# Six token blocks per x tile in passes, and a new order of the vector and scalar work around heads 1, 5, 7 and 12 to 15, in an eight-core Hymba decoder layer

## The chip, the cores and the metric

The kernel runs on 8 cores of one Trainium2 chip (two dies of four cores). Each core handles every eighth prompt token as its own queries (128 of them, plus one sample token), and computes keys and values for all 1,041 tokens itself; the cores do not exchange data. The metric is the device time of the slowest core, in microseconds (us). A difference of 2% is about what a measurement of this kernel can tell.

## The reference, cut to what matters

```python
hp = rms_norm(xp, norm_attn)                      # 16 meta tokens + 1024 prompt tokens, D = 1024
q_sb, k_sb, v_sb, q_fx, k_fx, v_fx, lf = project(hp, w_in, b_forget, q_norm, k_norm)
o_sb, o_fx = prompt_mixers(q_sb, k_sb, v_sb, q_fx, k_fx, v_fx, lf)   # 8 + 8 heads of 64
xp = xp + merge(o_sb, o_fx, out_norm_sb, out_norm_fox, w_out)
xp = xp + mlp(xp, norm_mlp, w_up, w_down)         # squared ReLU, 4096 wide
...
# stick-breaking: a = exp(log_sigmoid(z) + sum of log_sigmoid(-z) over the later keys), strictly causal
# forgetting:     p = softmax(q.k/8 + C[t] - C[s]),  C = cumsum(log forget gate)
```

The same layer is computed for 8 sample tokens, one per core, against paged caches of 1,024 keys. The new keys, values and log gates are outputs too.

## The kernel before, in words

The program is written by hand, engine by engine, with semaphores; nothing schedules it. Every engine runs its own list in order, so a wait in the list holds back all that stands behind it. TensorE takes each projection in three passes (`three_passes`, L1199 on): operands are split in a high part and a low part, and high*high, high*low and low*high are summed. ScalarE makes the high parts, VectorE the low ones.

**Front.** The eight x tiles (128 features by 1,042 tokens) arrive one by one. `ACT_FRONT` and `DVE_FRONT` list what ScalarE and VectorE do: `hi`/`lo` split a tile (L693, L958), `square` and `add` build the sum of squares over features (L697, L964), `V` splits the first value weights (L582, L859). TensorE first runs 8 warm-up matmuls on ones (L387) in the constants block and 8 more at the start of its main list. Then, per x tile k, it waits for the low part of the tile and of the weights and runs 3 passes for each of 5 token blocks (`ARRIVING`), each block in its own PSUM bank; after the last tile it computes a sixth block, then ("V", 0, 6), the column sums of squares (L1410, they wait for `summed`), ("V", 0, 7), and the row sums (L1419, which wait for `gate_tok` and for three emptied banks). ScalarE turns the column sums into `rcol`; VectorE, after its masks and the sum of own squares (L987), writes `gate_tok` (L991), and only then does ScalarE empty the five banks (`front_empty`, L681) and go on to V blocks 6 and 7, the split of the first key weights, and the two functions for `rstd` (L718, L720). The first query job q0 (L1243) needs the bank of V block 8, which ScalarE empties after these.

**Heads.** Head n has scores (L1355), the weights over keys on ScalarE and VectorE, a transpose of the weights (`turn`, L1379), copies of these out of PSUM (`turned_low`/`turned_tail` on ScalarE, L652/L657; `turned_high` on VectorE, L1061), and after each odd head the value product (`values`, L1400). Two PSUM banks (`JOB_BANKS`) take the filling work of each head: `FILL[n]` is run ahead of `turn(n)`, `BEFORE_SCORES[n]` behind it and ahead of `scores(n + 1)`, `BEFORE_VALUES[n]` behind these scores. A job can start when the job two places ahead of it has been emptied, by ScalarE for the kinds in `BY_ACT` and else by VectorE. Job kinds: K and q (projections), V (values), N (norm of keys), O (one tile of the output projection of the stick-breaking half), `dec_*` (the sample token against its cache).

Heads 0 to 7 are stick-breaking. Heads 8 to 15 use on VectorE `largest` (L1041, L1044: add the mask, maximum, negate), on ScalarE `weights_of` (L643: exponent with that bias), and on VectorE `normalise` (L1050, L1052). The last pair's keys are finished by `last_keys` (L1029, L1033), their high parts by `keys_high` (L629, L630 for queries, L633 for keys) and their low parts by `keys_low` (L935 queries, L938 keys).

**End.** After head 15 come the rest of the output projection (L1504), and a squared-ReLU MLP (L1692 up, L1700 down).

Of the kernel before, what the change touches and what calls it, by code (L numbers as in the profile page):

```python
# [28 lines left out]
P = 128  # L29
D = 1024  # L30
KT = D // P
# [6 lines left out]
HD = 64  # L38
# [32 lines left out]
WARM_UP = 8  # L71
# [25 lines left out]
def out_jobs(*tiles):  # L97
# [17 lines left out]
    12: key_jobs(7) + [("dec_decay",)] + out_jobs(0),  # L115
    13: out_jobs(1) + [("dec_max",)] + out_jobs(2),
# [5 lines left out]
BEFORE_SCORES = {12: norm_jobs(7)}  # L122
# [6 lines left out]
def emptied(job):  # L129
# [30 lines left out]
             ("hi", 4), ("square", 3), ("hi", 5), ("square", 4), ("hi", 6), ("hi", 7), ("square", 5), ("square", 6), ("square", 7)]  # L160
DVE_FRONT = [("lo", 0), ("V", 0, 0), ("lo", 1), ("add", 1), ("lo", 2), ("lo", 3), ("add", 2), ("V", 0, 1), ("lo", 4), ("add", 3),
             ("lo", 5), ("lo", 6), ("add", 4), ("lo", 7), ("add", 5), ("add", 6), ("add", 7)]
# [408 lines left out]
def heads_scalar(block, b, s):  # L571
# [5 lines left out]
    def _(act):  # L577
# [48 lines left out]
        def keys_high(p, h):  # L626
# [3 lines left out]
            act.activation(b["qs"][other, h, 0, :], b["q"][at, p, 0:OWN], ACT.Copy).then_inc(s["qs_hi"], 1)  # L630
            if h == 0:
                keys_ready(p)
            act.activation(b["ks"][at, h, 0:T], b["k"][at, :], ACT.Copy).then_inc(s["ks_hi"], 1)  # L633

# [104 lines left out]
        for n in range(LAST):  # L739
            fox, h, p = n >= NH // 2, n % 2, n // 2  # L740
            mine = [job for job in FILL[n] if job[0] in BY_ACT]
            first = 0 if fox or not h else 5 if n == 7 else 2
# [83 lines left out]
        keys_high(7, 0)  # L826
        weights_of(13)
        keys_high(7, 1)
# [21 lines left out]
def heads_vector(block, b, s):  # L850
# [5 lines left out]
    def _(dve):  # L856
# [207 lines left out]
        for n in range(LAST):  # L1064
# [76 lines left out]
            if new_keys:  # L1141
                keys_low(p + 1, 1)
# [11 lines left out]
            turned_high(n)  # L1154
            if n in (3, 5):
                g = n // 2 - 1
                dve.wait_ge(s["q_norm"], g + 1)
                q = b["q"][:, SB_PAIRS + 2 * g:SB_PAIRS + 2 * g + 2, :]
                dve.scalar_tensor_tensor(q, q, b["qk_gain"][:, 0:1], b["q_sq"][:, :, :], ALU.mult, ALU.mult
                                         ).then_inc(s["q_done"], 1)  # L1160

        last_keys()
        largest(13)
        keys_low(7, 0)
        empty(("O", 1))
        normalise(13)
        empty(("dec_max",))
        empty(("O", 2))
        keys_low(7, 1)
        turned_high(13)  # L1170
# [13 lines left out]
        largest(15)  # L1184
        normalise(15)
        empty(("dec_pages", 1))
# [20 lines left out]
def heads_tensor(block, b, s):  # L1207
# [3 lines left out]
    def _(pe):  # L1211
# [221 lines left out]
        warm_up(pe, b, WARM_UP)  # L1433

        for k in range(KT):
            pe.wait_ge(s["x_lo"], k + 1)
            pe.wait_ge(s["w_lo"], split_count(("V", 0, k // 4)))
            hi, lo = value_weights(b, 0, k)
            for blk in range(ARRIVING):
                t0, t1 = blk * P, (blk + 1) * P  # L1440

                last = three_passes(pe, front_values(ps, blk), (b["h_hi"][:, k, t0:t1], hi), (b["h_lo"][:, k, t0:t1], lo),
                                    k == 0, k == KT - 1)
            if k == KT - 1:
                last.then_inc(s["front_v"], 1)
        for blk in range(ARRIVING, FRONT_BLOCKS):
            t0, t1 = blk * P, (blk + 1) * P
            for k in range(KT):
                hi, lo = value_weights(b, 0, k)
                last = three_passes(pe, front_values(ps, blk), (b["h_hi"][:, k, t0:t1], hi), (b["h_lo"][:, k, t0:t1], lo),  # L1450
                                    k == 0, k == KT - 1)
        last.then_inc(s["front_v"], 1)
# [360 lines left out]
```

## Time and profile before

| | us |
|---|---|
| median of 3 runs (slowest core) | 457.65 |
| lowest and highest of the 3 | 457.35, 465.10 |
| the profiled execution, its own time | 455.07 |
| its span, first to last instruction of the slowest core (core 3) | 452.9 |
| shortest span of a core in it (core 7) | 447.1 |

The profiled execution took 2.2 us more than its longest span and 2.6 us less than the median of the runs. Rows of a timeline give start, duration, engine, line and operation, output<-inputs, count, and in square brackets how long the engine sat idle before it and what ended this. Rows of windows give the stretch, the busy time of the engine, the mean clock that TensorE was granted (1.00 is 2.4 GHz, 0.50 is 1.2 GHz), the busy share of the DMA engines and GB/s.

### The profile page before, as it was taken

The numbers are of one execution on the slowest core, as the hardware profiler recorded it, in microseconds if no ns is written. First come the engines' busy times: TensorE is split into PE (matmuls) and PEld (weight loads), VectorE is DVE, ScalarE is ACT, GpSimd is POOL, SyncE is SP. The second block draws the span as 40 slices with busy tenths as digits, with TensorE's granted clock in tenths as the row PEclk, the third lists the DMA queues.
The fourth block names the chain that finished last, engine by engine and source line by source line (L and its number), as shares of the span: only waits on it lengthen the run. The fifth ranks groups of instructions, "written<-read, shape, count | busy, mean of one in ns | idle before, by whom it ended". The sixth has DMA issues, their size and how long they took to land. (4 is left out here: it accounts for less than half of the span.)

```text
span 452.9 us, 7910 instructions; the slowest of 8 cores (447.1 to 452.9 us)
## 1 busy us (share of the span) xinstructions
PE 428.9 (95%) x3194; PEld 391.7 (86%) x3194; DVE 297.4 (66%) x441; ACT 219.7 (49%) x393; POOL 48.0 (11%) x63
## 2 busy tenths in 40 slices
PE   4899999989999999998999899997998999999997
PEld 4898899989998998987889798976688999999995
DVE  2993377684575766666444279547527988888885
ACT  3955544353164346375254137143318576656661
POOL 1035020000201221011001511410000000000000
PEclk9798999999999999999999999996989999999999
DMA  7864253510423293006201812575774889999701
GB/s 194 301 215 141 94 181 104 186 48 1 76 114 139 58 255 107 1 23 213 60 36 51 230 46 75 186 211 231 239 280 171 262 276 331 339 314 335 292 0 47
DMA packets 21045, 73.19 MB, mean 162 GB/s; under 512 B 3165, under 2 KB 3169, under 8 KB 21010
## 3 DMA queue, kind: packets, MB, share of 16 engines
q1 hardware_dynamic: 16018, 55.71, 37.9%
q0 software_dynamic: 4992, 16.99, 11.6%
q8 instruction: 25, 0.41, 0.4%
q14 instruction: 10, 0.08, 0.1%
HBM read 63.60 MB, written 9.09 MB: 161 GB/s over the span
## 5 line engine op out<-in xcount | busy, mean ns | idle before, releaser
L1202 PE MATMUL ps<-sb_w_hi,sb_h_hi 128*128 128x256 f32 (+3 forms) x288 | 84.2, 292 | 7.8 <-DVE sb_w_lo L859 6.2
L1203 PE MATMUL ps<-sb_w_lo,sb_h_hi 128*128 128x256 f32 (+3 forms) x288 | 82.7, 287 | 0.0
L1204 PE MATMUL ps<-sb_w_hi,sb_h_lo 128*128 128x256 f32 (+3 forms) x288 | 82.5, 286 | 0.0
L1692 PEld LDWEIGHTS ps<-sb_h,sb_late 128*128 128x128 f32 x512 | 61.6, 191 | 3.0 <-issue 0.9
L1202 PE MATMUL ps<-sb_h_hi,sb_w_hi 128*128 128x348 f32 (+1 forms) x192 | 62.5, 326 | 1.4 <-issue 1.4
L1692 PE MATMUL ps<-sb_h,sb_late 128*128 128x129 f32 x512 | 62.3, 274 | 0.8 <-ACT sb_h L1595 0.8
L1202 PEld LDWEIGHTS ps<-sb_w_hi,sb_h_hi 128*128 128x128 f32 (+1 forms) x288 | 53.0, 184 | 11.1 <-issue 6.5
L1203 PE MATMUL ps<-sb_h_lo,sb_w_hi 128*128 128x348 f32 (+1 forms) x192 | 61.9, 322 | 0.7 <-issue 0.7
L1204 PE MATMUL ps<-sb_h_hi,sb_w_lo 128*128 128x348 f32 (+1 forms) x192 | 61.8, 322 | 0.0
L1203 PEld LDWEIGHTS ps<-sb_w_lo,sb_h_hi 128*128 128x128 f32 (+1 forms) x288 | 53.1, 184 | 0.6
L1204 PEld LDWEIGHTS ps<-sb_w_hi,sb_h_lo 128*128 128x128 f32 (+1 forms) x288 | 53.0, 184 | 0.6
L1585 ACT ACTIVATE sb_d_hi<-sb_late 128x1024 fp32r<-128x1024 f32 x32 | 33.8, 1056 | 12.8 <-PE ps L1700 12.8
L1659 DVE SCALAR_TENSOR_TENSOR sb_new_sum<-sb_late,sb_u,sb_new_sum 128x1024 f32<-128x1024 f32 x31 | 39.6, 1278 | 0.0
L1630 DVE TENSOR_TENSOR sb_d_lo<-sb_late,sb_d_hi 128x1024 fp32r<-128x1024 f32 x32 | 39.0, 1222 | 0.9
L1202 PEld LDWEIGHTS ps<-sb_h_hi,sb_w_hi 128*128 128x128 f32 x192 | 36.1, 188 | 1.6 <-issue 1.6
L1203 PEld LDWEIGHTS ps<-sb_h_lo,sb_w_hi 128*128 128x128 f32 x192 | 36.2, 188 | 1.4 <-issue 1.3
L1204 PEld LDWEIGHTS ps<-sb_h_hi,sb_w_lo 128*128 128x128 f32 x192 | 36.2, 188 | 0.6 <-issue 0.6
L880 DVE TENSOR_TENSOR sb_k<-ps,sb_rstd 128x348 f32<-128x348 f32 (+1 forms) x24 | 12.3, 513 | 25.5 <-PE ps L1204 17.2
L1355 PE MATMUL ps<-sb_ks,sb_qs 128*128 128x348 f32 x96 | 25.4, 368 | 0.0
L758 ACT ACTIVATE sb_w<-sb_w 128x1040 f32<-128x1040 f32 x8 | 8.6, 1073 | 29.1 <-DVE sb_w L1086 29.1
L1700 PE MATMUL ps<-sb_d_hi,sb_u_hi 128*128 128x512 f32 x64 | 22.5, 433 | 0.0
L1379 PE MATMUL ps<-sb_ident,sb_w 64*128 64x64 f32 (+1 forms) x144 | 22.4, 276 | 0.0
(265 smaller groups left out, 742.8 us busy)
## 6 DMA issues: line engine op xcount, KB each, us to landing
sb_late<-w_late SPq DMA_DIRECT2D x64, 512.0 KB, 6.6
sb_raw<-w_first SPq DMA_DIRECT2D x22, 512.0 KB
k_out<-sb_k POOLq DMA_DIRECT2D x8, 520.5 KB
v_out<-sb_v POOLq DMA_DIRECT2D x4, 1024.0 KB, 4.8
sb_raw<-w_late SPq DMA_DIRECT2D x8, 512.0 KB
sb_raw<-x_all SPq DMA_DIRECT2D x4, 521.0 KB
sb_v<-x_all SPq DMA_DIRECT2D x4, 521.0 KB, 14.0
sb_cache<-w_v SPq DMA_DIRECT2D x2, 528.0 KB, 10.1
```

The source lines that it names most:

```text
L758: act.activation(b["w"][:, 0:TP], b["w"][:, 0:TP], ACT.Exp).then_inc(s["p_done"], 1)
L880: dve.tensor_tensor(b["k"][:, t0:t1], bank[:, 0:t1 - t0], b["rstd"][:, t0:t1], ALU.mult).then_inc(done, 1)
L1202: pe.matmul(out, hi[0], hi[1], start=start, stop=False, skip_group_check=True)
L1203: pe.matmul(out, hi[0], lo[1], start=False, stop=False, skip_group_check=True)
L1204: return pe.matmul(out, lo[0], hi[1], start=False, stop=stop, skip_group_check=True)
L1355: pe.matmul(z, b["qs"][:, n % 2, part, :], b["ks"][:, n % 2, t0:t1], start=(part == 0), stop=False)
L1379: last = pe.transpose(ps[0:keys, TURN_BANKS[r % 2], j * P + q0:(j + 1) * P], w[q0:, blk * P:blk * P + keys], b["ident"][q0:, q0:])
L1585: act.activation(d_hi[:, j % RING, :], tile("down", j), ACT.Copy).then_inc(d_high, 1)
L1630: dve.tensor_tensor(d_lo[:, j % RING, :], tile("down", j), f(d_hi[:, j % RING, :]), ALU.subtract).then_inc(low, 1)
L1659: dve.scalar_tensor_tensor(new_sum[:, :], tile("down", j), new, new_sum[:, :], ALU.mult, ALU.add).then_inc(low, 1)
L1692: last = pe.matmul(up_bank(j), tile("up", j)[:, k * P:(k + 1) * P], h2[:, k, :], start=(k == 0), stop=(k == KT - 1))
L1700: last = pe.matmul(ps[:, DOWN_BANKS[i], :], uu[:, j % RING, :], ww[:, j % RING, part_of], start=(j == 0 and uu is u_hi and ww is d_hi), st ...
```

## The change

- In the front, TensorE computes six token blocks with each x tile. It runs them pass by pass: the six high*high matmuls need only the tile's high part and the weights' high part, the next six the weights' low part, the last six the tile's low part. The separate sixth block goes. Six warm-up matmuls are added. ScalarE squares tiles 3, 4 and 5 one place earlier, VectorE adds squares 2 and 4 ahead of the low parts of tiles 3 and 6.
- In odd heads, VectorE copies the turned weights (`turned_high`) ahead of the second `keys_low`; in head 1 ScalarE empties one more value block ahead of the exponent.
- Head 12 loses the job O0. Head 13 has O0, dec_max, O1 ahead of its turn and O2 behind it (before: O1, dec_max, O2 ahead). VectorE takes the maximum of head 13 and two emptyings ahead of `last_keys`, and `normalise(13)` ahead of `keys_low(7, 0)`; ScalarE takes the exponent of head 13 ahead of the high part of the keys.
- In head 15, VectorE empties dec_pages ahead of `normalise`.

```diff
-    12: key_jobs(7) + [("dec_decay",)] + out_jobs(0),
-    13: out_jobs(1) + [("dec_max",)] + out_jobs(2),
+    12: key_jobs(7) + [("dec_decay",)],
+    13: out_jobs(0) + [("dec_max",)] + out_jobs(1),
...
-BEFORE_SCORES = {12: norm_jobs(7)}
+BEFORE_SCORES = {12: norm_jobs(7), 13: out_jobs(2)}
...
-            first = 0 if fox or not h else 5 if n == 7 else 2
+            first = 0 if fox or not h else {1: 3, 7: 5}.get(n, 2)
...
         queries_ready(7)
-        keys_high(7, 0)
+        queries_high(7, 0)
         weights_of(13)
+        own_keys_high(7, 0)
         keys_high(7, 1)
...
-            if new_keys:
-                keys_low(p + 1, 1)
...
             turned_high(n)
+            if new_keys:
+                keys_low(p + 1, 1)
...
+        largest(13)
+        empty(("O", 0))
+        empty(("dec_max",))
         last_keys()
-        largest(13)
+        normalise(13)
+        empty(("O", 1))
         keys_low(7, 0)
-        empty(("O", 1))
-        normalise(13)
-        empty(("dec_max",))
         empty(("O", 2))
+        turned_high(13)
         keys_low(7, 1)
-        turned_high(13)
...
         largest(15)
+        empty(("dec_pages", 1))
         normalise(15)
-        empty(("dec_pages", 1))
...
-        warm_up(pe, b, WARM_UP)
+        warm_up(pe, b, WARM_UP + 6)
+
+        def front_pass(k, tokens, weights, start, stop):
+            for blk in range(FRONT_BLOCKS):
+                last = pe.matmul(front_values(ps, blk), tokens[:, k, blk * P:(blk + 1) * P], weights, start=start, stop=stop,
+                                 skip_group_check=True)
+                if stop and blk in (ARRIVING - 1, FRONT_BLOCKS - 1):
+                    last.then_inc(s["front_v"], 1)
...
+            hi, lo = value_weights(b, 0, k)
+            pe.wait_ge(s["x_hi"], k + 1)
+            pe.wait_ge(s["w_hi"], split_count(("V", 0, k // 4)))
+            front_pass(k, b["h_hi"], hi, k == 0, False)
+            pe.wait_ge(s["w_lo"], split_count(("V", 0, k // 4)))
+            front_pass(k, b["h_hi"], lo, False, False)
             pe.wait_ge(s["x_lo"], k + 1)
+            front_pass(k, b["h_lo"], hi, False, k == KT - 1)
```

TensorE's main list begins like this before; L387 is the warm-up, and each group of three is one token block of x tile 0.

```order
L387 MATMUL ps<-sb_ones 128x128 x8
L1202 MATMUL ps<-sb_w_hi,sb_h_hi 128x264
L1203 MATMUL ps<-sb_w_lo,sb_h_hi 128x264
L1204 MATMUL ps<-sb_w_hi,sb_h_lo 128x264
L1202 MATMUL ps<-sb_w_hi,sb_h_hi 128x264
```

And this is its beginning now, with all of x tile 0 and the start of tile 1.

```order
L387 MATMUL ps<-sb_ones 128x128 x14
L1447 MATMUL ps<-sb_w_hi,sb_h_hi 128x264 x6
L1447 MATMUL ps<-sb_w_lo,sb_h_hi 128x264 x6
L1447 MATMUL ps<-sb_w_hi,sb_h_lo 128x264 x6
L1447 MATMUL ps<-sb_w_hi,sb_h_hi 128x264 x6
```

A matmul on the low part of the tokens (sb_h_lo) was third in the list and is now thirteenth.

VectorE's list at head 13 before; L1029 and L1033 are `last_keys`, L1041 and L1044 `largest`, L935 and L938 `keys_low`, L925 the emptying of an O job, L1050 and L1052 `normalise`, L896 dec_max, L1061 `turned_high`.

```order
L1029 SCALAR_TENSOR_TENSOR sb_k<-sb_k,sb_qk_gain,sb_norm 128x1042
L1033 TENSOR_TENSOR sb_dec_own<-sb_k,sb_q 128x1
L1041 ISA sb_w,sb_mx<-ps,sb_mask_fox 128x1044
L1041 ISA sb_mx 128x1
L1044 TENSOR_SCALAR sb_nmx<-sb_mx 128x1
L935 TENSOR_TENSOR sb_qs<-sb_q,sb_qs 64x128 x2
L938 TENSOR_TENSOR sb_ks<-sb_k,sb_ks 64x1042
L925 TENSOR_TENSOR sb_x_own<-sb_x_own,ps 128x129
L1050 RECIPROCAL sb_rden<-sb_den 128x1
L1052 TENSOR_SCALAR sb_w<-sb_w,sb_rden 128x1040
L896 TENSOR_REDUCE sb_dec_m<-ps 8x1
```

The same place now, under the changed kernel's line numbers (L1050 and L1053 `largest`, L934 an O job, L905 dec_max, L1038 and L1042 `last_keys`, L1059 and L1061 `normalise`, L944 and L947 `keys_low`).

```order
L1050 ISA sb_w,sb_mx<-ps,sb_mask_fox 128x1044
L1050 ISA sb_mx 128x1
L1053 TENSOR_SCALAR sb_nmx<-sb_mx 128x1
L934 TENSOR_TENSOR sb_x_own<-sb_x_own,ps 128x129
L905 TENSOR_REDUCE sb_dec_m<-ps 8x1
L1038 SCALAR_TENSOR_TENSOR sb_k<-sb_k,sb_qk_gain,sb_norm 128x1042
L1042 TENSOR_TENSOR sb_dec_own<-sb_k,sb_q 128x1
L1059 RECIPROCAL sb_rden<-sb_den 128x1
L1061 TENSOR_SCALAR sb_w<-sb_w,sb_rden 128x1040
L934 TENSOR_TENSOR sb_x_own<-sb_x_own,ps 128x129
L944 TENSOR_TENSOR sb_qs<-sb_q,sb_qs 64x128 x2
L947 TENSOR_TENSOR sb_ks<-sb_k,sb_ks 64x1042
```

The maximum moved from third to first, the first emptying of an O job and dec_max moved ahead of the keys, and the low keys moved behind the normalisation.

## Rows read from the trace of the kernel before

**Rows 1.** The page, part 1: busy time, share of the span, instructions.
```profile
PE 428.9 (95%) x3194; PEld 391.7 (86%) x3194; DVE 297.4 (66%) x441; ACT 219.7 (49%) x393; POOL 48.0 (11%) x63
```

**Rows 2.** Spans and granted clock of the longest and the shortest core.
```profile
core 3: 452.9 us, clock 0.977
...
core 7: 447.1 us, clock 0.989
```

**Rows 3.** Who waited for whom, TensorE, core 3: total, times, longest.
```profile
PE ps L1400 <- DVE sb_turned L1061: 2.4, 2, 1.5
```

**Rows 4.** Timeline of the front, core 3: start, duration, engine, line.
```profile
10.63 1.08 ACT L582 ACTIVATE sb_w_hi<-sb_cache 128x1056 fp32r<-128x1056 f32 x1 [1.05 <-DMA sb_cache<-w_v]
...
13.15 0.56 PE L1202 MATMUL ps<-sb_w_hi,sb_h_hi 128*128 128x264 f32 x1 [6.17 <-DVE sb_w_lo L859]
...
26.74 1.30 DVE L958 SCALAR_TENSOR_TENSOR sb_h_lo<-sb_v,sb_gains,sb_h_hi 128x1042 fp32r<-128x1042 f32 x1
...
30.65 1.25 DVE L964 TENSOR_TENSOR sb_norm<-sb_norm,sb_turned 128x1042 f32<-128x1042 f32 x1
...
34.73 2.01 DVE L987 TENSOR_REDUCE sb_own_sq<-sb_a 128x129 f32<-128x1032 f32 x1
...
35.93 2.06 PE L1410 MATMUL ps<-sb_ones,sb_norm 128*128 128x1 f32 x18
```

**Rows 5.** Timeline from the column sums to the first query job, core 3.
```profile
38.89 1.94 ACT L681 ACTIVATE sb_v<-ps,sb_rcol 128x256 f32<-128x256 f32 x5 [0.35 <-issue]
...
42.38 2.01 PE L1419 MATMUL ps<-sb_norm,sb_ones 128*128 128x512 f32 x6
42.86 0.49 ACT L607 ACTIVATE sb_v<-ps,sb_rcol 128x256 f32<-128x256 f32 x1
44.43 1.14 ACT L718 ACTIVATE sb_rstd<-ps,sb_eps 128x1042 f32<-128x1042 f32 x1 [1.08 <-PE ps L1419]
...
48.00 2.05 PE L1243 MATMUL ps<-sb_norm,sb_raw 128*128 128x129 f32 x16 [0.48 <-ACT sb_v L607]
```

**Rows 6.** Windows of TensorE, core 3: busy, granted clock, DMA share, GB/s.
```profile
10.00:12.00 2.00, 0.00 (x0) 0.77 1.03 321
...
38.00:40.00 2.00, 2.00 (x12) 0.59 0.77 178
```

**Rows 7.** The same windows view, core 0.
```profile
10.00:12.00 2.00, 0.91 (x7) 1.00 0.94 298
```

**Rows 8.** Timeline of head 1, ScalarE and TensorE, core 3.
```profile
92.98 1.08 ACT L758 ACTIVATE sb_w<-sb_w 128x1040 f32<-128x1040 f32 x1 [3.94 <-DVE sb_w L1086]
...
96.09 0.39 PE L1202 MATMUL ps<-sb_w_hi,sb_h_hi 128*128 128x256 f32 x1 [1.66 <-ACT sb_v L607]
```

**Rows 9.** Timeline of head 7, VectorE, core 3.
```profile
209.51 1.24 DVE L938 TENSOR_TENSOR sb_ks<-sb_k,sb_ks 64x1042 fp32r<-64x1042 f32 x1 [0.49 <-ACT sb_ks L633]
...
210.92 0.68 DVE L1061 COPY sb_turned<-ps 128x512 f32<-128x512 f32 x1
```

**Rows 10.** Timeline of heads 13 and 14, core 3: TensorE, VectorE, ScalarE.
```profile
303.75 1.06 PE L1255 MATMUL ps<-sb_q,sb_raw 128*128 128x129 f32 x8
304.10 1.30 DVE L1029 SCALAR_TENSOR_TENSOR sb_k<-sb_k,sb_qk_gain,sb_norm 128x1042 f32<-128x1042 f32 x1 [3.01 <-ACT sb_norm L637]
...
305.56 1.25 DVE L1041 CUSTOM_DVE_ANT_0 sb_w<-ps,sb_mask_fox 128x1044 f32<-128x1044 f32 x1
...
307.09 1.16 ACT L643 ACTIVATE sb_w<-sb_w,sb_nmx 128x1040 f32<-128x1040 f32 x1 [0.58 <-DVE sb_nmx L1044]
...
309.04 2.09 PE L1255 MATMUL ps<-sb_q,sb_raw 128*128 128x129 f32 x8 [4.12 <-DVE sb_x_own L925]
...
309.09 0.76 DVE L1052 TENSOR_SCALAR sb_w<-sb_w,sb_rden 128x1040 f32<-128x1040 f32 x1
...
315.47 1.25 DVE L1041 CUSTOM_DVE_ANT_0 sb_w<-ps,sb_mask_fox 128x1044 f32<-128x1044 f32 x1 [1.62 <-PE ps L1379]
```

**Rows 11.** Timeline of head 15, TensorE, core 3.
```profile
327.13 1.02 PE L1317 MATMUL ps<-sb_ones,sb_q_spread 128*128 128x1 f32 x8 [0.78 <-DVE sb_q_spread L921]
```

More of the change, by code:

```diff
@@ L159 @@
 ACT_FRONT = [("hi", 0), ("square", 0), ("V", 0, 0), ("hi", 1), ("square", 1), ("hi", 2), ("square", 2), ("hi", 3), ("V", 0, 1),
-             ("hi", 4), ("square", 3), ("hi", 5), ("square", 4), ("hi", 6), ("hi", 7), ("square", 5), ("square", 6), ("square", 7)]
-DVE_FRONT = [("lo", 0), ("V", 0, 0), ("lo", 1), ("add", 1), ("lo", 2), ("lo", 3), ("add", 2), ("V", 0, 1), ("lo", 4), ("add", 3),
-             ("lo", 5), ("lo", 6), ("add", 4), ("lo", 7), ("add", 5), ("add", 6), ("add", 7)]
+             ("square", 3), ("hi", 4), ("square", 4), ("hi", 5), ("square", 5), ("hi", 6), ("hi", 7), ("square", 6), ("square", 7)]
+DVE_FRONT = [("lo", 0), ("V", 0, 0), ("lo", 1), ("add", 1), ("lo", 2), ("add", 2), ("lo", 3), ("V", 0, 1), ("lo", 4), ("add", 3),
+             ("lo", 5), ("add", 4), ("lo", 6), ("lo", 7), ("add", 5), ("add", 6), ("add", 7)]
 def value_width(g):
@@ L624, in empty, with queries_high @@
                 act.activation(b["q_spread"][:, :], bank, ACT.Copy).then_inc(s["act_empty"], 1)
-        def keys_high(p, h):
+        def queries_high(p, h):
             at, other = slice(h * HD, (h + 1) * HD), slice((1 - h) * HD, (2 - h) * HD)
@@ L630, in keys_high, with own_keys_high @@
             act.activation(b["qs"][other, h, 0, :], b["q"][at, p, 0:OWN], ACT.Copy).then_inc(s["qs_hi"], 1)
+        def own_keys_high(p, h):
+            at = slice(h * HD, (h + 1) * HD)
             if h == 0:
@@ L633, in keys_high @@
             act.activation(b["ks"][at, h, 0:T], b["k"][at, :], ACT.Copy).then_inc(s["ks_hi"], 1)
+        def keys_high(p, h):
+            queries_high(p, h)
+            own_keys_high(p, h)
         def root_keys(p):
@@ L1431, in gate_turn @@
             last.then_inc(s["gate_proj"], 1)
-        warm_up(pe, b, WARM_UP)
-        for k in range(KT):
-            pe.wait_ge(s["x_lo"], k + 1)
[L1437 to L1452, printed above, removed]
+        warm_up(pe, b, WARM_UP + 6)
[5 more added lines that the diff above has]
+                    last.then_inc(s["front_v"], 1)
+        for k in range(KT):
+            hi, lo = value_weights(b, 0, k)
[4 more added lines that the diff above has]
+            front_pass(k, b["h_hi"], lo, False, False)
+            pe.wait_ge(s["x_lo"], k + 1)
+            front_pass(k, b["h_lo"], hi, False, k == KT - 1)
         run(("V", 0, 6))
```

## The prediction

> **What bounds the kernel now.** I read the page first. TensorE is busy 95% of the span [rows 1], so only three things can give time back: stretches in which it is idle, stretches in which it works at the lower of its two clock levels (1.2 in place of 2.4 GHz), and matmuls taken out. This change takes none out and adds six small ones in an idle stretch. The spans by core come next: the slowest core, 3, has the lowest mean clock of the two shown [rows 2], so part of what it loses is clock. Then I went through the waits of TensorE and looked up, in the timeline, what stands ahead of each. The places where TensorE stops are the ones that the diff touches.
>
> In the front, core 3 starts its first value matmul at 13.15, after 6.17 us of idleness, when the low part of the weights is made [rows 4]. That late start does not set the end of the front, though. The last low part of an x tile is done at 28.04 (26.74 + 1.30), and behind it stand 15 matmuls of that tile, 24 of block 6 and 24 of ("V", 0, 6). They have 264 columns, 0.11 us at 2.4 GHz and 0.125 us as spaced here, so 63 x 0.125 = 7.9 us, which ends at 35.93: just where the column sums start [rows 4]. The front is therefore bound by the last x tile, plus the matmuls kept behind it.
>
> **The front, step by step.** Now six matmuls need the last low part, and 24 of ("V", 0, 6) follow: 30 x 0.125 = 3.75 us. The low part of the last tile comes 0.2 us earlier by my count of VectorE's list (the same instructions stand ahead of it; it no longer sits idle before the low part of tile 4), at 27.8, so this alone would end at 31.6. The column sums also wait for the last addition, done at 31.9 [rows 4], 31.6 with the same shift. And TensorE must have kept up: it can start at 11.7, when the high part of the weights is there [rows 4], waits about 0.6 us for the low part at 13.0, and has 168 matmuls, 21 us at the higher level. That gives 11.8 + 0.6 + 21 = 33.4 at worst, some of it needing no wait, so 32.5 on core 3 and about 31.5 on a core whose tiles come sooner. The column sums start 3.4 us earlier than 35.93.
>
> Not all of this arrives. Behind the column sums ScalarE waits for `gate_tok`, and VectorE writes it only behind the masks and the sum of own squares, which end at 36.74 [rows 4]. They shift by just the 0.3 us that the additions gain. So the five banks are emptied from about 36.8, not 33.9. From there ScalarE's list is the chain: it took 4.46 us from 38.89 to 43.35 without idleness [rows 5]; 36.8 + 4.5 = 41.3. Then come the two functions of `rstd`, 2 x 1.1 = 2.2 us, to 43.5 (the row sums, 36.8 + 1.1 for three banks + 2.0, end at 39.9 and no longer hold them), and the emptying of block 8, 0.6 us: q0 at 44.1. On core 3 it was 48.00 [rows 5], 3.9 us later. But 1.6 us of that is clock. After the column sums, whose matmuls have one column each, core 3's clock fell (mean 0.59 in 38 to 40 us) [rows 6], and ("V", 0, 7), 24 matmuls, took from 37.99 to 42.38, 4.4 in place of 2.9 us [rows 4, 5]. A light stretch there remains (column sums, then 1 us of waiting for the emptied banks), so I let the slowest core keep one such loss. The front is worth **2.3 us**. Bounds: 3.9 if no core loses it; 0.5 if the clock is low for the first 3 us of matmuls on the slowest core and TensorE arrives late at the row sums.
>
> On the early clock: core 3 was idle from 6.98 to 13.15 and its clock fell in 10 to 12 us (mean 0.77) [rows 6]; core 0 started in 10 to 12 us and stayed at 1.00 [rows 7]. The six extra warm-up matmuls (1.5 us) and the earlier start (1.3 us) shorten core 3's gap to 3.4 us, which brings it near core 0's. The warm-up costs nothing, since TensorE is idle there.
>
> **Head 1.** TensorE waited 1.66 us for a bank that ScalarE empties only after the exponent and the high keys; ScalarE was idle for 3.94 us ahead of that exponent [rows 8]. The block to be emptied is done in that idle time. It goes whole: **1.7 us**; between 1.4 and 1.7.
>
> **Heads 5 and 7.** The value product waited twice for the turned copy, 2.4 us in all, 1.5 at the longest [rows 3], because the second `keys_low` (0.6 + 1.24 us, with a wait for ScalarE between) came first [rows 9]. With the copy first, both waits go: **2.4 us**. What is now late is `keys_low`, which the scores need a whole head later; VectorE's total before the next maximum is the same, less the wait. Between 2.0 and 2.6.
>
> **Heads 12 to 14.** O0 leaves head 12, so `scores(13)` and everything behind come 0.9 us earlier (1.06 us of matmuls [rows 10], less a wait for the squares of the keys). In head 13, taking times of before less 0.9: scores end at 302.7, the maximum runs 303.1 to 304.4, the exponent (1.16 + 0.19 us with its readout) 304.6 to 305.9. VectorE meanwhile empties O0 and dec_max (0.3 + 0.3) and does `last_keys` (1.30 + 0.16) [rows 10], until 306.5. Then it normalises: done at 307.5. Before, the weights were ready at 309.85 (309.09 + 0.76), and the turn waited for O2 until 311.1 because O2 itself had waited 4.12 us for the emptying of O1, and then took 2.09 us in place of 1.06 [rows 10]: low clock again. Now: turn from 307.5, O2 to 309.5, `scores(14)` at 309.6, which also need the low keys, done at 309.55. They end at 311.3. VectorE has still to copy and to do the second `keys_low`, until 312.35; this is the new late one, 1 us. So the maximum of head 14 starts at 312.4 in place of 315.47 [rows 10]: **3.1 us**. About 2 us of it are clock (1 for O2 and 1 for the turn and scores behind). If the clock falls all the same, the scores of head 14 end at 313.9 and only 1.4 us remain; if the other cores' longer low stretches go too, 3.6.
>
> Here a rule bears on it. TensorE was idle for 4.12 us before the low stretch [rows 10]; now it has two gaps, about 0.6 and 1.6 us, and between the second gap and O2 a microsecond of transposes. The Trainium skill (TensorE: Matmul & The Clock Gate, Part 4: PE-mode transpose) says that transposes do not count as busy for the clock gate. By that rule the second gap and the transposes would act as one quiet stretch of 2.6 us, and the clock might fall as before. No row here shows a transpose by itself setting the clock. That is rival one, below, worked out from rows.
>
> **Head 15.** dec_out waited 0.78 us for the emptied dec_pages [rows 11], which now comes ahead of `normalise`. The weights are then ready 0.6 us later, but the turn stands behind dec_out and O6 anyway: **0.8 us**; between 0.5 and 0.8.
>
> **Sum.** 2.3 + 1.7 + 2.4 + 3.1 + 0.8 = 10.3 us. From the profiled execution, 455.07 - 10.3 = 444.8; its time is 2.6 us under the median of the runs, so on that scale 457.65 - 10.3 = **447.4 us**, 2.2% less. With all low bounds, 5.8 us, it is 451.8; with all high ones, 12.6 us, 445.0.
>
> **Rivals.**
> 1. The clock still falls in the reordered places of whichever core is slowest. For: cores differ, and the metric takes the worst of eight; the quiet stretch of the rule above. Against: the gaps are less than half of what they were. Heads 12 to 14 then give 1.4 and the front 1.0: 10.3 - 1.7 - 1.3 = 7.3, or 450.4 us.
> 2. More is gained: no core keeps a low stretch after the column sums or in head 13. 3.9 in the front and 3.6 in heads 12 to 14: 12.4, or 445.2 us. For: core 7 had a mean clock of 0.989 and was 5.8 us shorter than core 3 [rows 2]. Against: eight cores must all be lucky.
> 3. Slower. The pass order starts the front on a cold engine and with a wait inside tile 0, and the clock stays low through it. At 1.2 GHz a 264-column matmul takes 0.22 us, so 168 of them take 37 us and end at 49 rather than at 32.5. Less the 1 us that TensorE would wait anyway ahead of the row sums, 15.5 us are lost against the forecast: 462.9 us, 5 more than before. It decides once more than some 110 of the 168 run low (11.3 us at 0.1 each). For: core 3's clock was low when the front began [rows 6]. Against: it rose in that same front before, during unbroken matmuls.
> 4. The turned copies help nothing, because a TensorE held back elsewhere (O jobs, banks) fills the place: 2.4 less, 449.8 us. The waits view shows nothing else behind those two waits, so this is small.
>
> **How the numbers follow.** Forecast 0.55, rival one 0.26, two 0.12, three 0.03, four 0.04. Faster by over 2% means under 448.5 us. The forecast's own range, 446.2 to 449.6, lies two thirds below that (0.38); rival two adds 0.12, a part of rival one 0.06: 0.56. Slower by over 2% would need more than rival three's whole price: 0.01. The rest, 0.43, is within 2%. The range takes in rivals one and two and the bounds of the sum, 445.0 and 451.8: 444.0 to 452.0.
>
> **What would show it.** Right: the first value matmul near 11.8 and the column sums near 32 on all cores; TensorE idle about 1 us ahead of the row sums; q0 near 44; no wait of L607 in head 1; no wait of the value products for the turned copy; two short gaps in place of the 4.12 us in head 13, O2 at 1.1 us, and about 9 us from `scores(13)` to `scores(14)`; no gap ahead of dec_out. Wrong: column sums still near 35, a low clock in the first 10 us of the front, O2 at 2.1 us, new waits of TensorE for `keys_low` at the start of a head's scores, or a gap in heads 2 to 10 that was not there.

## The result, and the profile after

The changed kernel takes 441.32 us, median of 5 runs (439.97 to 445.33). The kernel before, run again beside it on the same chip, takes 457.35 us (5 runs, 453.37 to 465.10). The ratio is 0.969, 95% interval 0.964 to 0.973: faster. On two other chips the same kernel gave 0.974 (0.970 to 0.978) and 0.973 (0.965 to 0.982). The forecast of 447.4 was too high, and 441.3 lies below its range of 444 to 452. All ratios, medians and middle cores below leave disturbed runs out, in which the cores of one die had a lower clock; the one profile of such a run is that of the kernel with 14 added matmuls in head 13, and its rows below are of cores on the other die.

The profiled execution took 445.33 us against 455.07 before. Its page, part 1, is of core 5 and answers to [rows 1], which is of core 3:

```profile
PE 427.3 (96%) x3206; PEld 388.7 (88%) x3206; DVE 297.1 (67%) x441; ACT 220.1 (50%) x393; POOL 50.2 (11%) x63
```

TensorE has twelve records more, two for each of the six warm-up matmuls, and still its busy time is 1.6 us less; less of it ran at the low clock (mean 0.992 against 0.977). The rest of the gain is idle time. The spans and clocks by core, against [rows 2]:

```profile
core 0: 437.8 us, clock 0.995
core 1: 437.9 us, clock 0.992
core 2: 438.8 us, clock 0.992
core 3: 437.2 us, clock 0.999
core 4: 438.4 us, clock 0.992
core 5: 443.6 us, clock 0.992
core 6: 438.8 us, clock 0.992
core 7: 436.8 us, clock 1.000
```

Seven cores are within 2 us, and one, core 5, is 5 us longer. What it lost stands below, and the change did not edit that place.

Where the time went is best seen by stages. The table takes, for each core, the time from the first score matmul of one head to that of the next, and gives the median core of one profiled execution each.

| stage (us) | before | after | gain | forecast |
|---|---|---|---|---|
| start to `scores(0)` | 64.1 | 61.6 | 2.45 | 2.3 |
| head 1 | 19.77 | 17.82 | 1.95 | 1.7 |
| heads 4 and 8 (with the value products of heads 3 and 7) | 20.73 + 19.26 | 19.75 + 17.71 | 2.53 | 2.4 |
| heads 12, 13, 14 | 19.60 + 10.49 + 8.26 | 18.83 + 9.14 + 8.30 | 2.08 | 3.1 |
| head 15 to the MLP's first matmul | 22.51 | 20.95 | 1.56 | 0.8 |
| sum | | | 10.57 | 10.3 |

Head 10 varies between cores in both (16.1 to 18.7 before, 16.2 to 22.4 after). The medians of the other heads and of the MLP (109.0 us) are equal to 0.1 us.

The row of heads 4 and 8 corrects a place. The prediction put the two waits for the turned copy at heads 5 and 7. The timeline of the kernel before (core 3) has the shorter one behind head 3, ahead of the product in the stage of head 4, and none behind head 5:

```profile
139.75 1.72 PE L1400 MATMUL ps<-sb_turned,sb_v 128*64 128x128 f32 x36 [0.91 <-DVE sb_turned L1061]
```

The front of core 5, timeline of TensorE (start, duration, engine, line, with the idle time before in brackets), answers to [rows 4, 5]:

```profile
9.26 0.96 PE L1447 MATMUL ps<-sb_w_hi,sb_h_hi 128*128 128x264 f32 x6 [0.44 <-ACT sb_w_hi L582]
10.46 1.01 PE L1447 MATMUL ps<-sb_w_lo,sb_h_hi 128*128 128x264 f32 x6 [0.24 <-DVE sb_w_lo L868]
...
32.45 2.06 PE L1420 MATMUL ps<-sb_ones,sb_norm 128*128 128x1 f32 x18
37.88 2.11 PE L1429 MATMUL ps<-sb_norm,sb_ones 128*128 128x512 f32 x6 [0.35 <-ACT sb_v L689]
...
43.78 2.05 PE L1253 MATMUL ps<-sb_norm,sb_raw 128*128 128x129 f32 x16 [0.66 <-ACT sb_v L607]
```

TensorE starts on the first tile as soon as the high part of its weights is made, and reaches the column sums 3.5 us earlier than core 3 did before; only 0.35 us of waiting stands ahead of the row sums. The first query job comes at 43.8.

The waits of TensorE on core 5, the longest first (in total, times, longest):

```profile
PE ps L1212 <- issue: 3.2, 2, 2.0
PE ps L1447 <- ACT sb_h_hi L701: 1.6, 1, 1.6
PE ps L1389 <- DVE sb_w L1061: 1.3, 1, 1.3
PE ps L387 <- DVE sb_ones L424: 1.1, 1, 1.1
PE ps L1265 <- DVE sb_x_own L934: 0.8, 1, 0.8
```

The waits for `sb_turned` [rows 3], for L607 in head 1 [rows 8] and for `sb_q_spread` [rows 11] are no longer in it. The 4.12 us of [rows 10] have become the two rows with 1.3 and 0.8. Head 13 on core 5, timeline of TensorE, at full clock:

```profile
301.25 1.16 PE L1265 MATMUL ps<-sb_q,sb_raw 128*128 128x129 f32 x8 [0.84 <-DVE sb_x_own L934]
303.72 1.05 PE L1389 MATMUL ps<-sb_ident,sb_w 64*128 64x64 f32 x8 [1.31 <-DVE sb_w L1061]
304.61 1.06 PE L1265 MATMUL ps<-sb_q,sb_raw 128*128 128x129 f32 x8
305.62 0.56 PE L1365 MATMUL ps<-sb_ks,sb_qs 128*128 128x348 f32 x2
```

and the same place on core 0:

```profile
294.29 1.16 PE L1265 MATMUL ps<-sb_q,sb_raw 128*128 128x129 f32 x8 [0.84 <-DVE sb_x_own L934]
296.75 1.47 PE L1389 MATMUL ps<-sb_ident,sb_w 64*128 64x64 f32 x8 [1.30 <-DVE sb_w L1061]
298.01 1.92 PE L1265 MATMUL ps<-sb_q,sb_raw 128*128 128x129 f32 x8
299.59 0.93 PE L1365 MATMUL ps<-sb_ks,sb_qs 128*128 128x348 f32 x2
```

The gaps are the same to 0.01 us, yet on core 0 the turn (the eight transposes of L1389) takes 1.47 in place of 1.05 and O2 1.92 in place of 1.06: the clock fell there, as it did on 5 of the 8 cores of this execution. Heads 13 and 14 together take 16.2 us on a core without that and 17.4 to 17.7 with it.

### The profile page after: what moved, and what is told of

Its sections match the earlier page's. It is cut to its first block and busy times, and to the rows that moved or that the text cites. A ratio compares the mean times of both kernels' runs of the same rounds, so it can differ in the third digit from the quotient of the medians.

```text
span 443.6 us, 7934 instructions; the slowest of 8 cores (436.8 to 443.6 us)
## 1 busy us (share of the span) xinstructions
PE 427.3 (96%) x3206; PEld 388.7 (88%) x3206; DVE 297.1 (67%) x441; ACT 220.1 (50%) x393; POOL 50.2 (11%) x63
## 5 line engine op out<-in xcount | busy, mean ns | idle before, releaser
L1212 PE MATMUL ps<-sb_w_hi,sb_h_hi 128*128 128x256 f32 (+3 forms) x240 | 68.5, 285 | 1.2 <-issue 1.2
L1213 PE MATMUL ps<-sb_w_lo,sb_h_hi 128*128 128x256 f32 (+3 forms) x240 | 67.4, 281 | 0.0
L1214 PE MATMUL ps<-sb_w_hi,sb_h_lo 128*128 128x256 f32 (+3 forms) x240 | 67.3, 280 | 0.0
L1212 PE MATMUL ps<-sb_h_hi,sb_w_hi 128*128 128x348 f32 (+1 forms) x192 | 63.6, 332 | 2.0 <-issue 2.0
L1700 PEld LDWEIGHTS ps<-sb_h,sb_late 128*128 128x128 f32 x512 | 61.6, 191 | 3.0 <-issue 0.9
L1213 PE MATMUL ps<-sb_h_lo,sb_w_hi 128*128 128x348 f32 (+1 forms) x192 | 63.1, 329 | 0.5 <-issue 0.5
L1214 PE MATMUL ps<-sb_h_hi,sb_w_lo 128*128 128x348 f32 (+1 forms) x192 | 62.9, 328 | 0.1
L1212 PEld LDWEIGHTS ps<-sb_w_hi,sb_h_hi 128*128 128x128 f32 (+1 forms) x240 | 42.2, 176 | 4.1 <-ACT sb_norm L614 1.6
L1214 PEld LDWEIGHTS ps<-sb_w_hi,sb_h_lo 128*128 128x128 f32 (+1 forms) x240 | 42.3, 176 | 0.6
L1213 PEld LDWEIGHTS ps<-sb_w_lo,sb_h_hi 128*128 128x128 f32 (+1 forms) x240 | 42.3, 176 | 0.6
L1593 ACT ACTIVATE sb_d_hi<-sb_late 128x1024 fp32r<-128x1024 f32 x32 | 33.8, 1058 | 12.7 <-PE ps L1708 12.7
L1389 PE MATMUL ps<-sb_ident,sb_w 64*128 64x64 f32 (+1 forms) x144 | 21.0, 262 | 1.3 <-DVE sb_w L1061 1.3
```

What stands on the lines that cost most here:

```text
L1212: pe.matmul(out, hi[0], hi[1], start=start, stop=False, skip_group_check=True)
L1213: pe.matmul(out, hi[0], lo[1], start=False, stop=False, skip_group_check=True)
L1214: return pe.matmul(out, lo[0], hi[1], start=False, stop=stop, skip_group_check=True)
L1389: last = pe.transpose(ps[0:keys, TURN_BANKS[r % 2], j * P + q0:(j + 1) * P], w[q0:, blk * P:blk * P + keys], b["ident"][q0:, q0:])
L1593: act.activation(d_hi[:, j % RING, :], tile("down", j), ACT.Copy).then_inc(d_high, 1)
L1700: last = pe.matmul(up_bank(j), tile("up", j)[:, k * P:(k + 1) * P], h2[:, k, :], start=(k == 0), stop=(k == KT - 1))
```

## The experiments

Twelve runs follow, four on each of three chips, with runs of the kernel before on the same chip. "Middle core" is the span of the fourth- and fifth-longest core (their mean), averaged over the runs; it feels less of what chance does to one core than the time does.

**The parts one at a time: the front.** The kernel before with the new lists, the warm-up and the passes:

```diff
-        warm_up(pe, b, WARM_UP)
+        warm_up(pe, b, WARM_UP + 6)
...
+            front_pass(k, b["h_hi"], hi, k == 0, False)
```

> The kernel before with the change's front alone (six blocks per tile in passes, six more warm-up matmuls, the two lists). Theory A (each part gives on every core what its stage shows, and the rest of the gain is low clock that only the slowest core had): the scores of head 0 start 2.3 to 2.7 us earlier on every core, the low stretches of the front get rarer, and the time is 3 to 6 us under before. Rival B (the whole surplus comes from the second half, heads 12 to 15): the time is 2.3 us under before, no more.

Ratio 0.998 (0.994 to 1.001); middle core 446.5 against 449.9 us. The stage up to `scores(0)` took 62.4 us (median of the cores). It was 64.1 in the profile of before, and 64.6 to 65.2 in the five other profiles with the old front. The gain in spans (3.3 us) is there, the gain in time hardly: the slowest core was 451.3 against 452.1. In the profiled execution this was core 7, with 33.0 us to the column sums, 31.6 from there to `scores(0)`, and 20.2 us in head 10. So the front gives some 2 us to most cores and little to the one that is latest.

**The rest without the front.** The changed kernel with the old front.

> The changed kernel with the front of before. Theory A: the sum of heads 1, 5, 7, 12 to 15 on a core is 7 to 8 us, and the slowest core gains a few more by clock: 9 to 12 us under before. Rival B (surplus all in heads 12 to 15): 13 us under before. If the parts simply add, this run and the front alone give together the 16 us of the whole change.

Ratio 0.980 (0.976 to 0.983), middle core 439.8. That is 10.1 us less than before, inside the expected 9 to 12. With the 3.3 us of the front alone it makes 13.4, and the whole change gave 12.1 and 12.7 on the two other chips. These two parts add up within 1.5 us.

**Turned copies first, and head 1.** The kernel before with

```diff
-            first = 0 if fox or not h else 5 if n == 7 else 2
+            first = 0 if fox or not h else {1: 3, 7: 5}.get(n, 2)
...
-            if new_keys:
-                keys_low(p + 1, 1)
...
             turned_high(n)
+            if new_keys:
+                keys_low(p + 1, 1)
```

> The kernel before with only the turned copies ahead of the second low keys, and one more value block emptied in head 1. Both theories: the waits of TensorE of 1.66, 0.91 and 1.49 us are gone on every core, 4.1 us, and nothing of the clock changes, since none of the three gaps had a low stretch behind it: 3.5 to 4.5 us under before.

Ratio 0.988 (0.985 to 0.991). Heads 1, 4 and 8 are 17.82, 19.76 and 17.71 us, to 0.01 those of the changed kernel: 4.5 us in the stages by the median core. The middle core went from 449.9 to 444.3 us and the time from 453.8 to 448.1: 5.6 us, more than the expected 3.5 to 4.5. In the waits of TensorE (core 5) neither the copy nor L607 stands any more, while the 4.1 us of head 13 do:

```profile
PE ps L1202 <- DVE sb_w_lo L859: 4.4, 1, 4.4
PE ps L1255 <- DVE sb_x_own L925: 4.1, 1, 4.1
```

Rival four of the prediction, that a TensorE held back elsewhere fills the place, falls.

The expectation also had it that none of the three gaps had a low stretch behind it. On core 6 of the kernel before there was one. Timeline and windows of TensorE there:

```profile
209.90 1.72 PE L1400 MATMUL ps<-sb_turned,sb_v 128*64 128x128 f32 x36 [1.50 <-DVE sb_turned L1061]
```

```profile
212.00:214.00 2.00, 2.00 (x8) 0.50 0.00 0
```

Head 8 took 20.81 us on this core and 19.26 on the others. One core did so in four of the five profiles with the old order, and no core of the 72 in the nine with the new one. Averaged over cores that is 0.2 us, so most of the surplus of 1.1 us stays unexplained.

**What of head 13 is clock.** The kernel before with 14 matmuls on ones laid into its gap of 4.12 us, their results overwritten:

```diff
+                if job == ('O', 2):
+                    pe.wait_ge(s["turn_dve"], n)
+                    for _ in range(14):
+                        pe.matmul(ps[:, TURN_BANKS[1], 0:P], b["ones"][:, :], b["ones"][:, :], start=True, stop=True)
                 run(job)
```

> The kernel before with 14 matmuls on ones put into TensorE's 4.12 us gap of head 13, ahead of O2; no other edit. It leaves the wait and takes away only the idleness. If low clock behind the gap costs what I read (O2, turn and scores at half speed), the clock stays at 1.00 through heads 13 and 14 and the time is 2 to 3 us under before. If the clock falls for another reason, or the low stretch costs nothing on the path, it is 0 to 0.5 us.

Ratio 0.996 (0.993 to 0.9996), middle core 447.1 against 449.9; the time fell by 0.8 us only (453.0 against 453.8). Heads 13 and 14 are 8.98 + 7.22 us on all eight cores, against 10.49 + 8.26 before: 2.5 us, with no instruction of the kernel moved. Windows of TensorE (busy, granted clock, DMA share, GB/s), core 0 of this kernel:

```profile
302.00:304.00 2.00, 1.00 (x9) 1.00 0.91 291
304.00:306.00 2.00, 2.00 (x18) 1.00 0.98 350
306.00:308.00 2.00, 2.00 (x16) 1.00 0.52 214
308.00:310.00 2.00, 2.00 (x30) 1.00 0.01 2
```

and core 0 of the kernel before, in the same place:

```profile
302.00:304.00 2.00, 0.00 (x0) 1.00 1.02 336
304.00:306.00 2.00, 0.00 (x0) 1.00 0.99 330
306.00:308.00 2.00, 1.87 (x10) 0.63 1.00 362
308.00:310.00 2.00, 2.00 (x11) 0.51 0.72 292
```

The cost behind the gap was clock, as the prediction had it (2 us there). The low clock of head 15 did not go with it. Head 15 still took 21.8 to 24.8 us, and the low clock started just behind its own gap (core 0, the row of the timeline and then the windows):

```profile
319.39 1.02 PE L1317 MATMUL ps<-sb_ones,sb_q_spread 128*128 128x1 f32 x8 [0.77 <-DVE sb_q_spread L921]
```

```profile
320.00:322.00 2.00, 2.00 (x12) 0.64 0.92 277
322.00:324.00 2.00, 2.00 (x12) 0.51 1.01 406
```

Core 1 had the same gap of 0.78 us there and stayed at 1.00.

**Head 15 alone.** The kernel before with `dec_pages` emptied ahead of `normalise(15)`:

```diff
         largest(15)
+        empty(("dec_pages", 1))
         normalise(15)
-        empty(("dec_pages", 1))
```

> The kernel before with one edit: dec_pages is emptied ahead of the normalisation of head 15. My prediction's price is 0.8 us. If this one gap of 0.78 us is also what makes the clock fall in head 15 (in the profile before on four of eight cores), the stretch from the scores of head 15 to the first MLP matmul is 21.0 us on all cores in place of 21.8 to 24.8, and the time is 1.5 to 2.5 us under before. If the low stretch there comes from head 13's, it stays on about half of the cores, and the time is 0.8 us under.

Ratio 0.996 (0.993 to 0.9995), middle core 447.9 against 450.2. Head 15 to the MLP is 20.94 to 20.96 us on all eight cores, though the clock still fell in head 13. The gap is gone, and with it the low clock (windows of TensorE, core 0; the readout of dec_out begins at 322.8):

```profile
318.00:320.00 2.00, 2.00 (x20) 1.00 1.04 211
320.00:322.00 2.00, 2.00 (x17) 1.00 0.97 219
322.00:324.00 2.00, 2.00 (x18) 1.00 1.00 377
```

So a wait of 0.78 us cost 0.87 us where the clock stayed up (21.82), 2.2 on other cores (23.19), and 3.9 at the worst (24.82); in the profiled execution of before four cores were of the first kind, three of the second, one of the third.

**Heads 12 to 14 alone.** The kernel before with the new job lists, `queries_high` and `own_keys_high` apart, and VectorE's new order in head 13:

```diff
-    12: key_jobs(7) + [("dec_decay",)] + out_jobs(0),
-    13: out_jobs(1) + [("dec_max",)] + out_jobs(2),
+    12: key_jobs(7) + [("dec_decay",)],
+    13: out_jobs(0) + [("dec_max",)] + out_jobs(1),
```

> The kernel before with the change's part on heads 12 to 14 alone (out tiles moved, maximum and exponent ahead of the keys in head 13, queries and keys split on ScalarE); the dec_pages order of head 15 stays. By the stage tables of the changed kernel: head 12 18.83 (19.60 before), head 13 8.2 to 9.4 (10.49), head 14 8.0 to 8.3; together 2.1 us where a low stretch stays and 3.4 where not. Predicted in my sum: 3.1. Rival: it gives under 1 us alone, since part of it comes from the turned copies ahead of the low keys.

Ratio 0.992 (0.989 to 0.996), middle core 446.7 against 450.2. Head 12 is 18.83, head 13 8.18 and head 14 7.98 us on all eight cores, 3.36 us less than before. No core had a low clock there, with the very gaps on which five cores of the changed kernel had one (core 0):

```profile
306.29 1.16 PE L1265 MATMUL ps<-sb_q,sb_raw 128*128 128x129 f32 x8 [0.84 <-DVE sb_x_own L934]
308.76 1.04 PE L1389 MATMUL ps<-sb_ident,sb_w 64*128 64x64 f32 x8 [1.31 <-DVE sb_w L1061]
```

The rival (under 1 us alone) falls.

The four parts run alone (front, turned copies with head 1, heads 12 to 14, head 15) took 3.3, 5.6, 3.5 and 2.2 us off the middle core. Their sum, 14.6, is some 2 us more than the 12.1 and 12.7 of the whole. Part of the surplus is head 13: alone it kept the clock up on eight cores, in the whole change it did not.

**The changed kernel again, and without its warm-ups.** First unchanged, on another chip, and then a third time:

> The changed kernel once more, on the chip and against the runs of before that the next three are compared with. If the 16 us are the kernel's and not the chip's, it is 12 to 16 us under before here too, with the cores' middle spans 10.3 to 12 us under those of before. If most of the surplus over my 10.3 us was the first chip's runs of before, it is 10 to 12 us under.

> The changed kernel unchanged, as the yardstick of this chip: 441 to 442 us, head 10 at 16.1 to 20.5 with a median near 18, head 13 with a low stretch on some cores. The kernel before on this chip: 454 if its 457.65 was the first chip's, 457 if it was not. The ratio is near 0.973 in the first case and 0.967 in the second.

Ratio 0.974 (441.8 against 454.3 us) and 0.973 (442.7 against 454.8); the second interval reaches past 2%. The low clock in head 13 came on 2 and on 4 of 8 cores. In each of the two profiles the front took 64.4 to 66.3 us on two cores, no less than the 64.1 of before. Then with `warm_up(pe, b, WARM_UP)` as before:

> The changed kernel without the six added warm-up matmuls. If they keep the clock up over the wait for the first weights, the low stretch at 10 to 17 us is back on most cores and twice as long on some, and the column sums start 0.5 to 1.5 us later there; the time is 0 to 1 us above the changed kernel. If they do nothing, clock and column sums are as in the changed kernel.

Ratio 0.971 (0.969 to 0.974), middle core 437.8 against 438.0. The clock fell between 10 and 16 us on seven of eight cores (in the profiles with the warm-ups on two to five of eight), as here on core 5,

```profile
10.00:12.00 2.00, 1.43 (x8) 0.84 0.86 303
12.00:14.00 2.00, 2.00 (x11) 0.50 0.90 273
```

and the column sums still came at 32.75 us (median) against 32.86 with the warm-ups. In the changed kernel TensorE waits once more for an x tile in that stretch (1.6 us for L701 in the waits above), so a slower clock is hidden: the six warm-ups give nothing that can be measured.

**The new slowest core.** Core 5's extra 5 us lie in head 10 (22.4 us, median 17.5). It also lost 1.3 us in head 5 (18.65 against 17.38), but had no low clock in heads 13 and 14. The timeline of TensorE there, and then the windows:

```profile
249.76 0.40 PE L1213 MATMUL ps<-sb_h_lo,sb_w_hi 128*128 128x348 f32 x1 [0.55 <-issue]
...
252.29 0.45 PE L1212 MATMUL ps<-sb_h_hi,sb_w_hi 128*128 128x348 f32 x1 [1.96 <-issue]
```

```profile
244.00:248.00 4.00, 3.96 (x25) 1.00 0.91 241
248.00:252.00 4.00, 1.69 (x7) 0.94 1.03 180
252.00:256.00 4.00, 3.69 (x12) 0.50 0.48 133
```

TensorE stopped with nothing in the profile to wait for, while all the DMA engines were busy; then the clock fell. Eight gathers of key pages and k_out of pair 5 are issued one behind the other just then, from 239.7 to 250.5 us; the gathers are all released by one event.

The other seven cores show what head 10 costs in the usual case. VectorE may write a new key tile only when k_out has read the old one, and it waits for that transfer, here on core 3:

```profile
249.41 0.52 DVE L889 TENSOR_TENSOR sb_k<-ps,sb_rstd 128x348 f32<-128x348 f32 x1 [6.56 <-DMA k_out<-sb_k]
```

On these seven the length of head 10 follows this row. Where it comes 9.4 us behind `scores(10)` head 10 is 16.2 us, and where it comes 11.3 us behind, 18.0.

A first edit lets pages 3 and 4 of the second half wait for the last key job of head 10, and 5 to 7 for a value job of head 11.

```diff
                 pool.wait_ge(s["job"], JOB[("dec_out", 0)] + 1)
+                if page in (3, 4):
+                    pool.wait_ge(s["job"], JOB[("K", 6, 2)] + 1)
+                elif page > 4:
+                    pool.wait_ge(s["job"], JOB[("V", 3, 6)] + 1)
```

> The changed kernel, but GpSimd holds the gathers of key pages 3 and 4 of the second half until the last K job of head 10, and those of pages 5 to 7 until a V job of head 11; before, it issues all eight right behind the first dec_out. Theory C (the slowest core is set by TensorE standing without instructions in head 10 while these gathers and the raw loads fill the DMA engines): head 10 takes 16.1 us on all cores in place of 16.2 to 22.4, the slowest core is no more than 2 us above the middle, and the time is 1 to 3 us under the changed kernel. Rival D (the stall comes from something else, such as the other die's load): head 10 scatters as before and the time is the same.

Head 10 is 16.09 us on all eight cores, and the time is the same as without (ratio 0.9735 against 0.9737): head 12 rose from 18.83 to 19.9 (up to 22.2). The loss has moved there. On core 3 VectorE waits for the next k_out, which now stands behind the late gathers:

```profile
283.19 0.52 DVE L893 TENSOR_TENSOR sb_k<-ps,sb_rstd 128x348 f32<-128x348 f32 x1 [7.25 <-DMA k_out<-sb_k]
```

A second edit has pages 5 to 7 let go at `("V", 3, 5)`, two value pages moved behind k_out, and the added warm-ups away. The third has the same, with eight matmuls on ones in the two gaps of head 13 (second fence):

```diff
+                    pool.wait_ge(s["job"], JOB[("V", 3, 5)] + 1)
...
-               11: [("k", 1, 6), ("k", 1, 7), ("v", 1, 0), ("v", 1, 1)], 12: [("v", 1, page) for page in range(2, 5)],
+               11: [("k", 1, 6), ("k", 1, 7)], 12: [("v", 1, page) for page in range(5)],
```

```diff
+                if job == ("O", 1):
+                    pe.wait_ge(s["turn_dve"], n)
+                    for _ in range(3):
+                        pe.matmul(ps[:, TURN_BANKS[1], 0:P], b["ones"][:, :], b["ones"][:, :], start=True, stop=True)
                 run(job)
+            if n == 13:
+                for _ in range(5):
+                    pe.matmul(ps[:, TURN_BANKS[1], 0:P], b["ones"][:, :], b["ones"][:, :], start=True, stop=True)
             turn(n, 0)
```

> The changed kernel without its six added warm-up matmuls and with the gathers of the second half's key pages spread: pages 3 and 4 wait for the last key job of head 10, pages 5 to 7 for the value job of block 5 in head 11, and the first two value pages are issued only after k_out of pair 6. My theory: TensorE runs short of instructions in head 10 when all eight key pages are released at once, so head 10 is 16.09 us on all eight cores (17.97 median in the changed kernel), and head 12 stays at 18.83 where the run before it with the pages held back longer had 19.9, since no gather is queued ahead of k_out(6). Middle core 1.5 to 2.5 us under the changed kernel run beside it, time 439 to 440.5. Rival: the loss moves again, to head 11 or 12 (17 to 20 us there), and the time stays within 0.5 us of the changed kernel.

> As the kernel before it in this call, with eight matmuls on ones laid into the two gaps of head 13 (three ahead of out tile 1, five ahead of the first turn). Their results are overwritten. Theory that the gaps of 0.84 and 1.31 us let the clock fall on some cores: head 13 at or below 8.3 us and head 14 at 7.98 on all eight cores, no low stretch between the scores of head 13 and those of head 15; worth 1.3 us on each core that had one, so 0.3 to 1.0 us on the middle core. Rival, that the fall comes by chance with what the other cores do: low stretches there on as many cores as without.

| all on one chip | time, us | ratio to before | middle core | slowest core |
|---|---|---|---|---|
| the changed kernel | 442.65 | 0.973 (0.965 to 0.982) | 437.5 | 441.3 |
| gathers spread, no warm-ups | 440.68 | 0.968 (0.963 to 0.973) | 437.4 | 439.6 |
| the same, gaps of head 13 filled | 439.71 | 0.967 (0.961 to 0.973) | 436.5 | 438.3 |

With the gathers spread, head 10 is 16.1 to 16.5 us, head 12 18.83 on six cores and up to 19.45 on two. The slowest core is 1.7 us shorter, and the middle one, which was expected to gain 1.5 to 2.5 us, gained nothing; the changed kernel beside it had a head 10 of only 16.4 us (median). With the gaps filled, heads 13 and 14 are 8.18 and 7.98 us on all eight cores, and the middle core is 0.9 us shorter, inside the expected 0.3 to 1.0. The kernel with heads 12 to 14 alone had the same values with its gaps open, so one profile does not prove that the filling keeps the clock up. This is the best version that ran, but the intervals overlap: 2 to 3 us better than the changed kernel is likely and not shown.

## Why the prediction was right and wrong

**Two steps failed: the base, and the price of the waits.** The first is "457.65 - 10.3 = 447.4", the move to "that scale". The median of three runs, 457.65, stood for the kernel before. On three other chips its medians were 453.8, 454.3 and 454.8; on the first chip the five runs reached from 453.4 to 465.1, and the lower four have a median of 456.5. The profiled execution, 455.07, was the better base, and the prediction had it in hand: 444.8. The range took its ends from the bounds of the terms around 457.65 and gave the base no spread of its own. That is 3 to 4 of the 6 us by which the forecast missed.

The other 2 to 3 us are in the change itself, as 444.8 is still above the measured 441.3. Beside the same runs of before, the changed kernel's middle core is 12.1 and 12.7 us shorter and its time 12.2 to 12.5 less, not 10.3. The prediction summed what one core, the slowest of one profile, lost at each wait. The term for head 15 took the length of its wait, 0.8 us, and put the low clock behind it at nothing. It gave 1.56 in the table, and 2.2 on the middle core where it ran alone.

**The stages of one pair of profiles, 10.6 us, match the 10.3 partly by luck.** The profile of before was a short one: its middle core was 448.6, against 449.9 to 450.2 averaged over the later runs. In it four cores had no low clock in head 15; in three of the four other profiles with that order it was two or three. Taken over all profiles, each stage averaged over every core that ran it in the old and in the new order, the change gives 11.0 us: front 2.1, head 1 2.0, heads 4 and 8 2.7, heads 12 to 14 2.3, head 15 1.9. Behind the waits of heads 7 and 15 in the kernel before, and of head 13 in the changed one, the clock fell on some cores and not on others, and the metric takes the worst of eight. Where the last 1 to 1.7 us of the 12.1 and 12.7 lie is not shown.

**Front, 2.3 forecast, 2.45 measured.** Column sums at 32.45 (forecast 32.5 for core 3, 31.5 elsewhere; the cores had 31.35 to 33.06), first query at 43.8 (44.1). The start was earlier than forecast, 9.3 to 11.0 in place of 11.8, and it made no difference: on core 5 TensorE then waited for an x tile (1.6 us for L701). The wait ahead of the row sums was 0.35 or less and not 1 us. The warm-up term, "costs nothing", holds; the warm-ups also gave nothing in time. Rival three, the slow front, did not come: the clock was low at its start on most cores without warm-ups, and hidden.

**Head 1, 1.7 forecast, 1.95 measured, above the bound of 1.7.** The idle time ahead of the bank was 1.66 us. The other 0.3 are busy time: on core 3, the same 149 records of this stage took 18.11 us before and 17.82 now, both at full clock.

**"Heads 5 and 7", 2.4 forecast, 2.53 measured.** Right in size and cause. The places were heads 3 (0.91 us) and 7 (1.5 us): the waits view [rows 3] gives the number of waits and not where they are. `keys_low`, which now comes later, held nothing up.

**Heads 12 to 14, 3.1 forecast.** Right where the clock stays (3.36 us, all eight cores in the part alone), too much where it falls (2.08 for the median core of the changed kernel). The bounds of 1.4 and 3.6 held both. The two gaps were 0.84 and 1.31 (forecast 0.6 and 1.6), O2 1.06. The new late one was the second `keys_low`, as written: VectorE on core 5 takes the maximum of head 14 right behind it,

```profile
307.15 1.23 DVE L947 TENSOR_TENSOR sb_ks<-sb_k,sb_ks 64x1042 fp32r<-64x1042 f32 x1
308.42 1.25 DVE L1050 CUSTOM_DVE_ANT_0 sb_w<-ps,sb_mask_fox 128x1044 f32<-128x1044 f32 x1
```

with no idle time between.

**Rival one happened in part.** The clock fell in head 13 on 5, 2 and 4 of 8 cores in three executions of the changed kernel, and cost 1.0 to 1.5 us in heads 13 and 14 there (priced at 1.7). The front did not lose its part (priced at 1.3) in the first of these three; in the other two it was no shorter than before on two cores each. The Trainium skill (TensorE: Matmul & The Clock Gate, Part 4: PE-mode transpose) says that a transpose-mode matmul does not count as busy for the clock gate in the way that another matmul does. By that the second gap and the turn behind it would be one quiet stretch, and the fall on some cores is in line with it. It is not decided by it: in one kernel with the same gaps and the same turn the clock fell on none of eight cores, and with the gaps filled and the transposes left as they are it fell on none either. What decides it from core to core is open.

**Head 15, 0.8 forecast ("between 0.5 and 0.8"), 1.56 measured.** The wait of 0.78 us was priced at its own length. The row of the wait [rows 11] says nothing of what follows it; windows behind it, on all cores of the same trace, would have shown a low clock on four of the eight. With this edit alone the stage lost 0.87, 2.2 or 3.9 us, by core.

**Rival two**, at 445.2, had the direction, and none of its conditions was met: some cores did keep low stretches.

## What to carry to other kernels

A short wait in a nearly full TensorE is priced by two numbers: its own length, and the chance that the clock falls behind it; look at the windows behind each wait on all cores, not on one. When the metric is the slowest of eight cores, take the base of the forecast from as many runs as there are, and give it a spread. Transfers that one event releases together can hold up a transfer between or behind them in the queue, and moving them moves that wait: ask which engine waits for the last one. A wait in a view of totals has no place; find its row before you say which head it belongs to.

## What the runs showed of the hardware

- A gap of 0.77 or 0.78 us ahead of `dec_out`'s readout, between stretches of full work, was followed by a granted clock near 0.5 on some cores and not on others (core 0 and core 1 of one execution). With the gap taken away it happened on no core of eight. A gap of 1.50 us behind head 7 was followed by 0.50 on core 6 of the kernel before, and on no other core of it.
- On core 5 TensorE stopped for 0.55 and 1.96 us with nothing to wait for that the profile shows, while the DMA share was 1.03. The profile lists no instruction transfer between 249 and 253 us, so a late one is not what it shows, and the cause stays open. With the gathers spread out, no core of 24 had such a stop in head 10; head 10 took 16.09 us on 21 of them and 16.6 at most, against 16.09 on 17 of 88 cores in the kernels with the gathers together.
- In some kernels one or two of eight cores lost 2 to 4 us between the column sums and `scores(0)` (33.4 in place of 29.4 us). There ScalarE began `rstd` (L726) 3 us late, in a stop that names no engine of the core, and the clock fell behind it. The cause was not found; it stays open.
